# A mixer stage reordered: first slot of the triangular inverse, one normalising round, and the sample tile's chain over two slots

### What does this kernel compute?

```python
def _gla(...):                      # _hgrn2 ends alike
    o, S = _chunked_gla(q, heads(gk), heads(gv), heads(log_a), s0)
    o = _rms(o, norm_w) * jax.nn.silu(heads(gg.astype(F32)))
...
def _rwkv7(...):
    def step(S, inp):
        r_t, w_t, k_t, v_t, kk_t, a_t = inp
        sa = jnp.einsum('bhij,bhj->bhi', S, -kk_t)
        S = S * w_t[:, :, None, :] + sa[..., None] * (kk_t * a_t)[:, :, None, :] + v_t[..., None] * k_t[:, :, None, :]
        return S, jnp.einsum('bhij,bhj->bhi', S, r_t)
...
def _stick_breaking(q, k, v, q_pos0, bias):
    z = ...; log_1m = jnp.where(mask, jax.nn.log_sigmoid(-z), 0.0)
    between = lax.cumsum(log_1m, axis=3, reverse=True) - log_1m
    weights = jnp.exp(jnp.where(mask, jax.nn.log_sigmoid(z) + between, -jnp.inf))
```

### Which lines change?

In the first slot `ta` and `xb` of level 32 are put between the parts of batch 1's inverse, and its scatter goes behind them. `la_norm` and `la_mix` become one item each for both tiles, with a buffer for each, so the sample's square doesn't wait for the prompt's transposes; the update of the states moves from `la_norm` to `la_mix`. The serial chain of `SMP` is begun in slot 6 (`rhs` and `solve` behind tile 5's) and carried into slot 7 (`out`, `state`, `turn`, then tile 6's). The constant products behind an item of `SMP` are two instead of four, as for all others. The diff leaves out the rest of the `la_mix` part on VectorE and ScalarE, which only loops over both tiles, and the line that starts the store of the states with `la_mix`.

The order from `ta 7 16`'s surroundings on, before: `d_turn 7, xb 6 64, init 7, d_z, ta 7 16, rhs 8, d_e, solve 8, xb 7 16, d_o, out 8, state 8, ta 7 32, turn 8, rhs 6, ...`; changed: `d_turn 7, ta 6 64, solve 8, d_z, xb 6 64, init 7, d_e, ta 7 16, out 8, d_o, xb 7 16, state 8, ta 7 32, turn 8, rhs 6, ...`, with `rhs 8` ahead of them, behind `xb 6 32`.

```diff
--- before.py
+++ after.py
@@ -256,10 +256,11 @@
         spread[len(rw) - 1] = 1
     rw.append(("scatter", 0))
     spread[len(rw) - 1] = 8
+    chain = []
     for n in range(NT):
-        chain = serial(n - 1) if n else []
-        if n == OWN:
-            chain = serial(SMP) + serial(n - 1)
+        chain += serial(n - 1) if n else []
+        if n == OWN - 1:
+            chain += serial(SMP)
         b = 1 if n == 0 else (n + 1) // 2 if n % 2 and 1 < n < NT - 1 else None
         inverse = [("inverse", b, part) for part in range(INVERSE_PARTS)] if b else []
 
@@ -273,11 +274,11 @@
                 if inverse:
                     rw.append(inverse.pop(0))
 
-        extra = 1 + (n == OWN)
+        late = n >= OWN - 1
         rw.append(("init", n))
         rw.append(("ta", n, 16))
         part()
-        fill(extra)
+        fill()
         if n % 2 == 0 and 3 < n + 3 < NT:
             rw.append(("front", n + 3))
             if n == 2:
@@ -285,32 +286,39 @@
             rw.append(("gather", (n + 2) // 2))
         part()
         rw.append(("xb", n, 16))
-        part(2)
-        if b:
+        if n:
+            part(2)
+        if n and b:
             rw.append(("scatter", b))
-        fill(extra)
+        fill()
         if n % 2 and n + 3 < NT:
             rw.append(("front", n + 3))
         if n in (5, 6):
             rw.append(("rmat", (SMP, OWN)[n - 5]))
         rw.append(("ta", n, 32))
-        fill(extra)
+        if n == 0:
+            part()
+        fill(1 + (n == OWN))
         rw.append(("xb", n, 32))
-        fill(extra - 1)
+        if n == 0:
+            part()
+            rw.append(("scatter", b))
+        fill(late)
         if n:
             rw.append(("nat", n))
         if n == 5:
             rw.append(("nat", SMP))
         rw.append(("ta", n, 64))
-        fill(extra - 1)
+        fill(late)
         rw.append(("xb", n, 64))
-        fill(len(chain))
+        if n != OWN - 1:
+            fill(len(chain))
     rw += serial(OWN)
     other = []
     for x in range(2):
         other += [("la_sc", x, j) for j in range(8)] + [("la_sc8", x)]
     other.insert(9, ("la_s0",))
-    other += [("la_o",), ("la_norm", 0), ("la_mix", 0), ("la_norm", 1), ("la_mix", 1)]
+    other += [("la_o",), ("la_norm",), ("la_mix",)]
 
     other += [("sb_z", NT - 1), ("sb_m", NT - 1)]
     for kt in range(NT - 1, -1, -1):
@@ -1116,14 +1124,14 @@
         q_pad = at(_o + 1088, 2, H, NS)
         la_pads = at(_o + 1152, 2, H, P)
         assert _o + 1152 + 2 * H * P <= WREG + 4096
-        la_ss = at(XS + 1024 + 3 * OW + 2 * GW, 2 * H)
-        la_el = at(XS + 1032 + 3 * OW + 2 * GW, 3, 2)
+        la_ss = at(XS + 1024 + 3 * OW + 2 * GW, 2, 2 * H)
+        la_el = at(XS + 1040 + 3 * OW + 2 * GW, 3, 2)
         la_x = at(FREED, 8, 3, OW)
         la_b = at(FREED + 24 * OW, 3, OW)
         la_kb = at(FREED + 27 * OW, 3, OW)
         la_att = at(XS, 2, H, P)
         k3 = at(XS + 1024, 3, OW)
-        la_on = at(XS + 1024 + 3 * OW, 2 * GW)
+        la_on = (at(XS + 1024 + 3 * OW, 2 * GW), la_pads[:, 0].rearrange("p h t -> p (h t)"))
         _o = XS + 2 * (NT + 1) * GW
         rw_rh, rw_u, rw_yc, rw_ysq = (at(_o + n * GW, GW) for n in range(4))
         rw_ms = at(_o + 4 * GW, 2, H)
@@ -1643,12 +1651,12 @@
                                             skip_group_check=True)
                     ins.then_inc(S("la_op"), 1)
             elif kind == "la_mix":
-                z = item[1]
-                r = (P, NS)[z]
-                pe.wait_ge(S("la_n"), z + 1)
-                for a in range(4):
-                    ins = pe.transpose(ps[:, 6 + z, a * r:(a + 1) * r], la_on[0:r, a * P:(a + 1) * P], ident[0:r, 0:r])
-                ins.then_inc(S("la_tp"), 1)
+                for z, r in enumerate((P, NS)):
+                    pe.wait_ge(S("la_n"), z + 1)
+                    for a in range(4):
+                        ins = pe.transpose(ps[:, 6 + z, a * r:(a + 1) * r], la_on[z][0:r, a * P:(a + 1) * P],
+                                           ident[0:r, 0:r])
+                    ins.then_inc(S("la_tp"), 1)
 
         def la_vector(dve, step, item):
             kind = item[0]
@@ -1728,29 +1736,31 @@
                                                   small[:, y])
                 ins.then_inc(S("la_att"), 1)
             elif kind == "la_norm":
-                z = item[1]
-                r = (P, NS)[z]
-                dve.wait_ge(S("la_sq"), z + 1)
-                dve.tensor_reduce(la_ss[0:r, :], la_on[0:r, :].rearrange("p (h e) -> p h e", e=HD), AX, ALU.add)\
-                    .then_inc(S("la_v"), 1)
-                dve.wait_ge(S("la_v"), z + 1)
-                step(dve.tensor_tensor(la_on[0:r, :].rearrange("p (x c) -> p x c", x=2),
-                                       ps[0:r, 6 + z, :].rearrange("p (x c) -> p x c", x=2), gateN[0:r, :, z, :],
-                                       ALU.mult))
-                dve.wait_ge(S("la_rs"), z + 1)
-                dve.tensor_tensor(la_on[0:r, :].rearrange("p (h e) -> p h e", e=HD),
-                                  la_on[0:r, :].rearrange("p (h e) -> p h e", e=HD),
-                                  la_ss[0:r, :].unsqueeze(2).broadcast_to([r, 2 * H, HD]), ALU.mult).then_inc(S("la_n"), 1)
-                if z == 1:
-                    dve.wait_ge(S("s0_in"), 16)
-                    dve.wait_ge(S("la_e"), len(LEVELS) + 1)
-                    for zz, s0 in enumerate((s_prefix, s0_in)):
-                        for a in range(3):
-                            x = a // 2
-                            c = slice(a * P, (a + 1) * P) if x == 0 else slice(0, GW)
-                            ins = dve.scalar_tensor_tensor(s_tail[:, x, zz, c], s0[:, x, c], la_el[:, a, zz:zz + 1],
-                                                           s_tail[:, x, zz, c], ALU.mult, ALU.add)
-                    ins.then_inc(S("la_fin"), 1)
+                for z, r in enumerate((P, NS)):
+                    dve.wait_ge(S("la_sq"), z + 1)
+                    dve.tensor_reduce(la_ss[0:r, z], la_on[z][0:r, :].rearrange("p (h e) -> p h e", e=HD), AX, ALU.add)\
+                        .then_inc(S("la_v"), 1)
+                    dve.wait_ge(S("la_v"), z + 1)
+                    dve.tensor_tensor(la_on[z][0:r, :].rearrange("p (x c) -> p x c", x=2),
+                                      ps[0:r, 6 + z, :].rearrange("p (x c) -> p x c", x=2), gateN[0:r, :, z, :],
+                                      ALU.mult).then_inc(S("la_gated"), 1)
+                for z, r in enumerate((P, NS)):
+                    dve.wait_ge(S("la_gated"), z + 1)
+                    dve.wait_ge(S("la_rs"), z + 1)
+                    dve.tensor_tensor(la_on[z][0:r, :].rearrange("p (h e) -> p h e", e=HD),
+                                      la_on[z][0:r, :].rearrange("p (h e) -> p h e", e=HD),
+                                      la_ss[0:r, z].unsqueeze(2).broadcast_to([r, 2 * H, HD]), ALU.mult)\
+                        .then_inc(S("la_n"), 1)
+            elif kind == "la_mix":
+                dve.wait_ge(S("s0_in"), 16)
+                dve.wait_ge(S("la_e"), len(LEVELS) + 1)
+                for zz, s0 in enumerate((s_prefix, s0_in)):
+                    for a in range(3):
+                        x = a // 2
+                        c = slice(a * P, (a + 1) * P) if x == 0 else slice(0, GW)
+                        ins = dve.scalar_tensor_tensor(s_tail[:, x, zz, c], s0[:, x, c], la_el[:, a, zz:zz + 1],
+                                                       s_tail[:, x, zz, c], ALU.mult, ALU.add)
+                ins.then_inc(S("la_fin"), 1)
 
         def la_act(act, item):
             kind = item[0]
@@ -1778,27 +1788,22 @@
                         ins = act.activation(la_x[:, 7, a, :], la_b[:, a, :], ACT.Exp, scale=la_scale(x))
                     ins.then_inc(S("la_e"), 1)
             elif kind == "la_norm":
-                z = item[1]
-                r = (P, NS)[z]
-                act.wait_ge(S("la_op"), z + 1)
-                if z == 1:
-                    act.wait_ge(S("la_tp"), 1)
-                act.activation(la_on[0:r, :], ps[0:r, 6 + z, :], ACT.Square).then_inc(S("la_sq"), 1)
-                act.wait_ge(S("la_v"), z + 1)
-                v = la_ss[0:r, :]
-                act.activation(v, v, ACT.Ln, scale=1.0 / HD, bias=eps_col[0:r, :]).then_inc(*did("act"))
-                act.wait_ge(*so_far("act"))
-                act.activation(v, v, ACT.Exp, scale=-0.5).then_inc(S("la_rs"), 1)
+                for z, r in enumerate((P, NS)):
+                    act.wait_ge(S("la_op"), z + 1)
+                    act.activation(la_on[z][0:r, :], ps[0:r, 6 + z, :], ACT.Square).then_inc(S("la_sq"), 1)
+                for z, r in enumerate((P, NS)):
+                    act.wait_ge(S("la_v"), z + 1)
+                    v = la_ss[0:r, z]
+                    act.activation(v, v, ACT.Ln, scale=1.0 / HD, bias=eps_col[0:r, :]).then_inc(*did("act"))
```

(30 more changed lines are left out.)

### Where does the old version spend its time?

The page is one execution under the profiler, slowest core; times in us unless marked ns, Lnnn a source line. Parts: engine busy times, 40 slices in busy tenths (PEclk is TensorE's granted clock), DMA queues, the critical chain, the costliest instruction groups (busy, mean ns, idle before and its releaser), DMA issues.

```text
span 680.2 us, 11308 instructions; the slowest of 8 cores (669.1 to 680.2 us)
## 1 busy us (share of the span) xinstructions
PE 616.2 (91%) x4780; PEld 564.8 (83%) x4780; DVE 288.5 (42%) x632; ACT 198.1 (29%) x444; POOL 58.1 (9%) x83
## 2 busy tenths in 40 slices
PE   0999999899988998989888898989999989999995
PEld 0999999789878887869757776768989989999995
DVE  4858566750350221573877548462331361110003
ACT  3735007141231422334662324433222111110001
POOL 3005220000011010000001223220000000000000
PEclk9999999799989999979998889987878989999999
DMA  8513231200300100510312121211039199999600
GB/s 238 184 54 102 67 95 58 63 1 0 125 1 1 63 1 18 169 59 11 100 36 51 48 59 28 80 27 45 1 99 307 40 296 315 314 337 327 243 1 34
DMA packets 41546, 69.64 MB, mean 102 GB/s; under 512 B 10512, under 2 KB 21400, under 8 KB 41240
## 3 DMA queue, kind: packets, MB, share of 16 engines
q1 hardware_dynamic: 40728, 66.82, 31.7%
q0 software_dynamic: 768, 2.10, 1.1%
HBM read 63.87 MB, written 5.04 MB: 101 GB/s over the span
## 4 chain that ended last, share of the span: by engine, by line
PE 76%; DVE 13%; DMA 4%; ACT 3%; issue 2%; POOL 0%; SPq 0%; DVEq 0%; ACTq 0%
PE ps L599 10%; PE ps L601 10%; PE ps L600 10%; PE ps L2302 8%; PE ps L2288 8%; PE ps L2048 3%; DMA buffer<-in_w_in 2%; DMA buffer<-in_x 2%; PE ps L746 2%; PE ps L1320 2%; PE ps L1341 1%; PE ps L2078 1%; DVE w_in_split L594 1%; DVE buffer L1263 1%; PE ps L1614 1%
## 5 line engine op out<-in xcount | busy, mean ns | idle before, releaser
L599 PE MATMUL ps<-w_in_split,h_hi 128*128 128x256 f32 (+3 forms) x320 | 97.6, 305 | 4.5 <-DVE w_in_split L594 4.3
L599 PE MATMUL ps<-h_hi,w_in_split 128*128 128x344 f32 (+3 forms) x256 | 81.4, 319 | 19.7 <-DVE h_lo L559 16.3
L600 PE MATMUL ps<-w_in_split,h_hi 128*128 128x256 f32 (+3 forms) x320 | 95.4, 298 | 0.0
L601 PE MATMUL ps<-w_in_split,h_lo 128*128 128x256 f32 (+3 forms) x320 | 95.3, 298 | 0.0
L601 PE MATMUL ps<-h_hi,w_in_split 128*128 128x344 f32 (+3 forms) x256 | 79.0, 309 | 0.0
L600 PE MATMUL ps<-h_lo,w_in_split 128*128 128x344 f32 (+3 forms) x256 | 78.9, 309 | 0.0
L974 ACT ACTIVATE buffer<-ps,buffer 128x256 f32<-128x256 f32 (+5 forms) x61 | 27.8, 472 | 134.4 <-PE ps L601 81.9
L599 PEld LDWEIGHTS ps<-h_hi,w_in_split 128*128 128x128 f32 (+2 forms) x256 | 48.5, 190 | 21.7 <-issue 20.6
L599 PEld LDWEIGHTS ps<-w_in_split,h_hi 128*128 128x128 f32 (+1 forms) x320 | 56.4, 176 | 7.9 <-issue 3.5
L2302 PE MATMUL ps<-buffer 128*128 128x136 f32 x512 | 59.5, 279 | 0.0
L2302 PEld LDWEIGHTS ps<-buffer 128*128 128x128 f32 x512 | 59.4, 190 | 0.0
(11 more groups left out here) (306 smaller groups left out, 948.9 us busy)
## 6 DMA issues: line engine op xcount, KB each, us to landing
buffer<-in_w_up SPq DMA_DIRECT2D x8, 2048.0 KB, 26.6
buffer<-in_w_down SPq DMA_DIRECT2D x8, 2048.0 KB, 29.5
buffer<-in_w_in SPq DMA_DIRECT2D x28, 512.0 KB, 4.2
buffer<-in_w_out SPq DMA_DIRECT2D x2, 2048.0 KB, 15.1
buffer<-in_x SPq DMA_DIRECT2D x2, 1376.0 KB, 17.5
stored_m<-buffer SPq DMA_DIRECT2D x4, 512.0 KB
buffer<-stored_x SPq DMA_DIRECT2D x4, 512.0 KB
buffer<-in_x SPq DMA_DIRECT2D x2, 688.0 KB, 10.2
```

The lines of the kernel that those rows point to most:

```text
L599: pe.matmul(out, a_hi, b_hi, start=first, stop=False)
L600: pe.matmul(out, a_hi, b_lo, start=False, stop=False)
L601: return pe.matmul(out, a_lo, b_hi, start=False, stop=last)
```

### How long did it take before?

| what | us |
|---|---|
| time, median of 3 runs (range) | 681.57 (680.74 to 682.19) |
| profiled execution: time, span of its slowest core | 682.01, 680.2 |
| spans of the 8 cores | 669.1 to 680.2 |
| TensorE busy, weight loads beside it | 616.2 (91%), 564.8 (83%) |
| VectorE, ScalarE, GpSimd busy | 288.5, 198.1, 58.1 |
| stretch 345 to 385: TensorE, VectorE busy; granted clock | 34.59, 25.23; 0.91 |
| stretch 475 to 502: TensorE, VectorE busy; granted clock | 26.88, 8.50; 0.94 |
| stretch 502 to 532: TensorE, VectorE busy; granted clock | 30.00, 5.09; 0.77 |

### What was predicted before the run?

VectorE was taken to bound the first slot, TensorE slots six and seven; -1.1 - 0.6 + 0.5 = -1.2 us on 681.6 gave 680.4 us, range 677.6 to 683.2 us.

### Did it help?

The edit cost 1.4% of the run time.

The changed kernel takes 690.48 us (median of 5, 689.21 to 696.73) against 681.57 us before, a ratio of 1.0142 with a 95% interval of 1.0108 to 1.0176. It is slower by 1.4%, outside the range of the prediction.

The account below looks back on a forecast made before the run.

Parts of the forecast that it names:

- First slot, -1.1 us forecast: First slot, bounded by VectorE: 4.2 us of idle for level-32 products becomes about 3.1, once; 1.1 us off.
- Slot 2, no change forecast: Slot 2 of the mixer stage: the prediction gave it no term, only the first slot and slots six and seven.
- Fewer constant products and the wait at `d_e`, -0.6 us forecast: Slots six and seven: halved constant products save 4.3 us, TensorE idles about 3.7 at `d_e`; gain about 0.6.
- Clock behind that wait, +0.5 us forecast: Slots six and seven, TensorE: a lower clock behind the gap at `d_e` likely costs some 0.5 us.
- its way to the slower side: Gap at `d_e` drops TensorE's clock for longer: about 3 us more, 683.4 us; slower by over 0.2%: chance 0.23.

### Why was the prediction wrong?

**Main cause of the outcome.** TensorE stands idle in longer single pieces and works longer at its low clock. In the mixer stage (slots 0 to 7, average of the cores) its time at the low level rose from 31.6 to 51.2 us, and over the cores of either kernel every us of it goes with about 0.4 us of length: some 8 of the 10.1 us by which the stage grew (166.0 to 176.1). Two waits stand out: 3.4 us in one piece for the normalising round in slot 0 (1.6 before), and 3.1 us at `d_e`, the sample's page attention, which waits for running sums on VectorE and waited for nothing before. Behind the first the clock was low on all 8 cores. At the second it was already low from small products, for 3.4 us on six of 8 cores before and for 10.2 us or more on all 8 now. With nothing but constant products put into these two waits the stage took 166.1 us, with 23.0 at the low clock, and the average span of the cores over all executions was 675.4 us, against 684.4 with the change and 673.8 before. The slowest core, which is the kernel's time, stayed 3.0 us above the kernel before (683.4 beside 680.4): the average core is 1.6 us longer than there, and the slowest one lies 7.2 us above the average instead of 4.7. What spreads the cores more is open. The filled waits did not restore the old stage part by part: slots 0 to 2 stayed 4.1 us longer than before, and slots six and seven became 3.1 us shorter, since the products also took away low-clock time that the kernel before had.

The second cause is the item order in slots 0 to 2. With everything from `sb_z 7` on at its old place these slots took 57.2 instead of 62.1 us (before 55.5), and, with the waits filled in both, 55.6 instead of 59.6. The two causes overlap, as the item order also makes TensorE wait. Not separated is how much of the low clock in slots six and seven comes from the wait and how much from the halved constant products: no run has the one without the other.

**First slot, -1.1 us forecast, +3.1 measured; this is the step that failed.** The prediction counted VectorE alone: 4.2 us of idle time for the level-32 products become 3.1, and the rest runs through to the transpose of `init 1`, which opens the next slot. That part came near. With the other mixers' items back at their old places VectorE idled 3.2 us, and the way from its transpose of level 16 to that of `init 1` took 14.3 us instead of 15.0 on average of the cores. (The 4.2 were those of the slowest core; the average was 4.0, with 2.75 on the two cores without low clock.) Two things were left out. The larger is TensorE, which was taken to be out of the sum: it waited 3.4 us for the merged normalising round, lost its clock and was itself the last. With the old places put back, VectorE's transpose was done 2.5 us before TensorE came to use it, and the slot took 22.2 us, 1.7 more than before. The other is that two items fewer in the list draw `sb_z 7`, the first scores of the prompt's attention, to a place ahead of `init 1`; VectorE waits 2.25 us for its products and works 1.1 us on them before it may turn the tile for slot 1. That wait followed from TensorE's lateness: with the two waits filled VectorE did not wait for these products at all, and the slot took 20.9 us with `sb_z 7` ahead and 21.0 without. In no run with the changed first slot was it shorter than before (20.5).

**Slot 2, no change forecast, +2.7 us.** The same shift puts `sb_z 5` ahead of `init 2`; TensorE waits 1.86 us there on every core. In this slot it then runs at the low clock for 6.1 us on average of the cores (0.4 before), right behind that wait on three cores and later on the others, so that this wait brings all of it is not shown. Only the slots that the diff names were looked at, though two items taken from a list that is dealt out evenly move everything behind them.

**Fewer constant products and the wait at `d_e`, -0.6 us forecast before the clock.** The runs don't contradict this. The wait was 3.1 us (3.7 forecast). Over the cores of a kernel, the length of slots six and seven goes with the time at the low clock in nearly a straight line; drawn to zero low-clock time it gives 48.6 us before and 47.5 after, a difference of -1.1, and with one slope of 0.42 for both it is -0.1. No core of the changed kernel had less than 17 us at the low clock, so either is an extrapolation.

**Clock behind that wait, +0.5 us forecast.** Mis-sized: time at the low clock in these slots rose from 15.6 to 25.5 us, and the same lines have a slope of 0.40 and 0.44 us per us, so this term is about 9.9 x 0.42 = 4.2 us. The Trainium skill (TensorE: Matmul & The Clock Gate, "HAM oscillation — how this bites in real kernels") prices such time at 1 - 1.2/2.4 of its length, by which an estimate would be 5.0 us; the measured slope is a little lower, and the measurement decides. The prediction named this as its way to the slower side, but with 3 us, and it held the fall of the clock for a cost of slots six and seven alone, while slots 0 to 2 had 5.5 us more of it too (11.6 to 17.1).

The sum of the failed terms: first slot 4.2 us worse than forecast, slot 2 2.7, slot 1 0.8 (not taken apart), clock 3.7. That is 11.4 on -1.2, about the 10.1 us found in the slots.

### What carries over to other kernels?

Where one list orders the work of all engines, taking items out moves all that is dealt out behind them: print the list before and after, and look at what stands between the last piece of a slot and the first of the next on the engine that hands it over. Price a new wait on TensorE with its own length and about 0.4 us for every us at the low clock behind it, and count that stretch from a trace, not from the gap. A gap that can't be closed may be worth filling with products that nobody reads: here 27 calls (54 instructions) took 10 us off the mixer stage and 9 us off the average span of the cores (684.4 to 675.4 us). It is no guarantee: with the same filling and another item order ahead of it, slot 7 ran 13.8 us at the low clock on 6 of 8 cores, and the kernel was 0.5% slower than the one before.

### What did the runs show of the hardware?

Behind TensorE's wait of 3.4 us in slot 0 the granted clock was at the low level on all 8 cores, for 6.8 to 13.7 us; with constant products in that wait it stayed at the full level through the slot on all 8. That work behind a wait starts at the low clock agrees with the Trainium skill (TensorE: Matmul & The Clock Gate, "HAM oscillation — how this bites in real kernels"), which tells it of waits for transfers; here the waits are for VectorE. Shorter waits are less clear: behind the one of 1.86 us ahead of slot 2 the clock was low within 1.5 us on 4 of 8 cores.

The clock also fell with no wait. In the kernel before, TensorE was busy without a gap over the 3.6 to 4.7 us of the sample's page scores (36 products of 32 columns), and on 7 of 8 cores the low level began within these or at their end.

The same order of instructions gave slot 7 lengths of 25.2, 28.9 and 32.4 us on different cores of one execution, with 7.6, 16.8 and 24.6 us at the low clock. The kernel's time is that of its slowest core, so such a spread costs even where the average doesn't move.
